# All attention scores from f16 high and low parts with 64-row contractions, two heads on the two halves of TensorE's array

## The chip, the core and the metric

The kernel runs on one core of a Trainium2 chip. A core has TensorE (PE, matrix products, with its weight loads as PEld), VectorE (DVE), ScalarE (ACT), GpSimd (POOL) and SyncE (SP, which issues the DMAs). Each runs its own list of instructions in order, and they wait for one another through semaphores. The metric is the time of one execution in microseconds on the device.

## What is computed

Two requests, 512 and 1024 tokens of width 1024, go through two layers with shared weights. In each layer a hidden row h gives, by one projection, the inputs of two groups of 8 heads. Group A (latent attention, here heads 0 to 7) has queries and keys of 64 plain and 32 rotary columns, the rotary key being one for all heads; group B (grouped-query attention, heads 8 to 15) has 64 columns, and two key heads for eight query heads.

```
qa = (rms_norm(q_lat, g_qa) @ w_uq).reshape(B, S, 8, 96)      # 64 plain, then 32 rotated
kv = (rms_norm(kv_lat, g_kva) @ w_ukv).reshape(B, S, 8, 128)  # 64 plain key, 64 value
ka = concatenate([k_nope, broadcast(rotate(k_rope, t))], -1)
qb = axial_rotate(rms_norm(qb, g_qn), row, col); kb = axial_rotate(rms_norm(kb, g_kn), row, col)
s = einsum(q, k) * scale;  p = softmax(s);  o = p @ v         # in float32, all keys
y = concatenate([oa * silu(z_a), ob * silu(z_b)]) @ w_out;  x = x + gate * y
```

## The kernel before

The work goes through four instances: layer 0 with 512 tokens, layer 0 with 1024, then the same for layer 1. Each instance has a **key stage** and a **query stage**, both over tiles of 128 tokens.

In the key stage (`key_step`, its rounds in the table `KEY_ROUNDS`) a tile's h is transposed (`h^T`, written by VectorE with scale and shift into `hT`), projected (`kv`), its latent normalised by GpSimd and turned (`kv^T`), and multiplied out (`kv_up0`, `kv_up1`) to plain keys and values. GpSimd rotates the rope key and the grouped keys. Finished key rows are turned (`k_a^T0`, `k_a^T1`, `k_b^T`) into `KTa` (96 rows, f32, one block a head) and `KTb` (f16 high and low parts).

In the query stage a tile takes 16 steps, one a head. A **step h** has on TensorE, in this order: `turn(h)` turns the head's probabilities into PSUM (4 transposes for each 512 keys); side rounds; `scores(h + 2)`; `mix(h)`, the products of probabilities and values (of the head before in the stages with 512 keys, where `delay` is 1); further side rounds. For the turned block ScalarE makes an f16 high part (`move_pt`, line 1166) and VectorE the low part (`move_pt`, line 1014), and `mix` waits for both. VectorE takes the maximum of the scores (`row_max`), ScalarE the exponential (`exponentials`, head h + 1 in step h).

**Side rounds** are the rest of the layer in pieces: the projections, transposes and gates of the next tile, and the output product of the last one. The tables `FINISH`, `GATE_A`, `GATE_B`, `PREPARE` and `TURN` give the step and whether it stands before or after the mix; `/0` and `/1` are two halves of one product. All of them use one PSUM bank, `SIDE`, which VectorE's copy sets free (`mm_free`). Heavy ones (z, q_b, q_lat, the output) are in steps 0 to 3, 6 to 8 and 10 to 13. Scores use two pairs of banks in turn, one head in each. A step takes its order on VectorE from `tile` at line 1038: with 1024 keys low part, side copy, maximum of h + 2; with 512 keys side copy, maximum of h + 2, low part.

Scores of group A are one f32 product over 96 rows for each 512 keys, those of group B two f16 products over 128 rows, 64 of high and 64 of low part:

```
if h < HEADS:
    last = product(out[:, keys], [QTa[0:QK, h, :]], [KTa[:, h, keys]])
else:
    last = product(out[:, keys], [QTb[:, j, :]] * 2, [KTb[:, a, j // 4, keys] for a in (0, 1)])
```

The program prints these functions here with the lines of the profile.

## Time and profile before

| | |
|---|---|
| median of 3 runs | 2576.42 us (2576.12 to 2578.54) |
| the profiled execution's span, first to last instruction | 2575.7 us |
| TensorE busy | 2396.8 us, 93% |
| VectorE busy | 1343.9 us, 52% |
| ScalarE busy | 974.0 us, 38% |
| GpSimd busy | 789.5 us, 31% |
| chain of work that ended last | PE 75%, DVE 15%, issue 5%, ACT 2% |
| mean granted clock of TensorE | 0.980 |

The chain is followed back from the last instruction to what released each piece. A matmul is shown as one record with start and length; records overlap by a tail, so the rate is read from start to start. An f32 matrix product has two records, an f16 product or a transpose one.

### The profile page before, as it was taken

Reading aid. Unit: us, or ns where it says so; the run is one execution under the profiler, and the core shown is the slowest. Engines: PE = TensorE matmul, PEld = TensorE weight load, DVE = VectorE, ACT = ScalarE, POOL = GpSimd, SP = SyncE. Lnnn points to the kernel's source line nnn. Section 1 sums busy time; section 2 is a strip of 40 time slices with the busy share of each in tenths; the row PEclk is TensorE's granted clock in tenths of the full one; section 3 lists DMA queues with packets and bytes.
Section 4 is the critical chain, followed back from the end, with each engine's and each line's share of the span. In section 5 each row is a group of like instructions: output and inputs, shape, how many; then the busy total and the mean of one; then the engine's idle time right before and its main releaser. Section 6 shows DMA issues by size and latency. Waiting matters only on the chain.

```text
span 2575.7 us, 44323 instructions
## 1 busy us (share of the span) xinstructions
PE 2396.8 (93%) x16106; PEld 1409.9 (55%) x16106; DVE 1343.9 (52%) x2390; ACT 974.0 (38%) x2202; POOL 789.5 (31%) x1325
## 2 busy tenths in 40 slices
PE   6689999899999999999989899979899999999997
PEld 1344554455566566666555455545556656656654
DVE  0444444375656565555545444537555556555563
ACT  0223333133444444444422333422344444444442
POOL 0454321274421231232116632237442123123210
PEclk9799999899999999999999999999999999999999
DMA  7621112121000000000242000023000000000001
GB/s 237 222 96 58 54 52 85 58 94 38 9 9 25 16 24 8 24 17 0 73 155 98 9 17 25 33 101 122 9 9 10 33 24 16 24 33 25 0 25 41
DMA packets 63228, 129.42 MB, mean 50 GB/s; under 512 B 6687, under 2 KB 31365, under 8 KB 63125
## 3 DMA queue, kind: packets, MB, share of 16 engines
q1 hardware_dynamic: 63128, 128.09, 14.3%
q8 instruction: 64, 1.05, 0.2%
q14 instruction: 36, 0.29, 0.0%
HBM read 115.44 MB, written 12.63 MB: 50 GB/s over the span
## 4 chain that ended last, share of the span: by engine, by line
PE 75%; DVE 15%; issue 5%; ACT 2%; POOL 1%; DMA 1%; DVEq 0%; SPq 0%; POOLq 0%; ACTq 0%
PE psum L577 58%; PE psum L567 10%; PE psum L770 6%; DVE region L1019 3%; DVE nmax L1002 3%; DVE hT L882 3%; ACT region L1171 1%; DVE region L977 1%; DVE region L1028 0%; DVE region L979 0%; POOL region L1225 0%; PE psum L571 0%; ACT region L1147 0%; DVE KTa L944 0%; DMA Wq<-in_w_ada 0%
## 5 line engine op out<-in xcount | busy, mean ns | idle before, releaser
L1171 ACT ACTIVATE region<-psum 128x512 f16<-128x512 f32 x640 | 353.5, 594 | 769.2 <-PE psum L567 769.2
L577 PE MATMUL psum<-Wq,hT 128*128 128x512 f32 (+1 forms) x1536 | 611.0, 544 | 1.6 <-DVE hT L882 0.6
L1019 DVE TENSOR_TENSOR region<-psum,region 128x512 f16<-128x512 f32 x640 | 415.6, 682 | 293.4 <-ACT region L1171 292.8
L567 PE MATMUL psum<-ident,region 128*128 128x128 f32 (+1 forms) x3208 | 436.9, 277 | 21.5 <-DVE Va L917 10.5
L1002 DVE TENSOR_REDUCE nmax<-psum 128x1 f32<-128x1024 f32 (+1 forms) x384 | 398.6, 1038 | 41.9 <-PE psum L577 41.1
L577 PEld LDWEIGHTS psum<-Wq,hT 128*128 128x128 f32 x1536 | 285.0, 191 | 245.5 <-issue 224.9
L567 PEld LDWEIGHTS psum<-ident,region 128*128 128x128 f32 (+1 forms) x3208 | 356.5, 140 | 105.7 <-issue 78.6
L577 PE MATMUL psum<-Wout,region 128*128 128x512 f32 x768 | 354.5, 607 | 8.5 <-DVE region L987 6.7
L577 PE MATMUL psum<-KTa,region 96*128 96x512 f32 x640 | 311.9, 603 | 18.6 <-DVE region L977 12.9
L1225 POOL TENSOR_TENSOR region<-region,rope_sb 128x64 f32<-128x64 f32 (+3 forms) x384 | 158.3, 434 | 337.7 <-DVE region L973 321.3
L1163 ACT ACTIVATE region<-psum,nmax,unscale 128x1024 f32<-128x1024 f32 (+1 forms) x192 | 204.4, 1064 | 141.7 <-DVE nmax L1005 141.3
L1225 POOL TENSOR_TENSOR rsum<-sums,v_scale 128x8 f32<-128x8 f32 x48 | 9.7, 203 | 775.0 <-ACT region L1163 775.0
L577 PEld LDWEIGHTS psum<-Wout,region 128*128 128x128 f32 x768 | 143.9, 194 | 163.4 <-issue 145.4
L1163 ACT ACTIVATE region<-psum,nmax 128x1024 f32<-128x1024 f32 (+1 forms) x192 | 186.9, 973 | 114.1 <-DVE nmax L1002 112.2
L770 PEld LDWEIGHTS psum<-Vb,region 128*128 128x128 f16 x3840 | 136.6, 98 | 120.1 <-DVE region L1019 50.1
L770 PEld LDWEIGHTS psum<-Va,region 128*128 128x128 f16 x3840 | 136.7, 98 | 112.7 <-DVE region L1019 53.9
L770 PE MATMUL psum<-Vb,region 128*128 128x64 f16 x3840 | 152.6, 194 | 26.2 <-DVE region L1019 13.4
L577 PE MATMUL psum<-KTb,region 128*128 128x512 f16 x640 | 169.5, 379 | 1.2 <-DVE region L961 1.2
L577 PE MATMUL psum<-region,hT 128*128 128x416 f32 x384 | 149.5, 545 | 20.5 <-DVE hT L882 20.3
L968 DVE SCALAR_TENSOR_TENSOR region<-region,psum 128x512 f32<-128x512 f32 x48 | 33.0, 688 | 251.7 <-ACT region L1147 251.7
L577 PEld LDWEIGHTS psum<-KTa,region 96*128 96x128 f32 x640 | 108.7, 192 | 93.5 <-issue 81.0
L770 PE MATMUL psum<-Va,region 128*128 128x64 f16 x3840 | 148.3, 193 | 10.6 <-DVE region L1019 5.9
(110 smaller groups left out, 2156.3 us busy)
## 6 DMA issues: line engine op xcount, KB each, us to landing
Wout<-in_w_out SPq DMA_DIRECT2D x8, 2048.0 KB, 11.9
Va<-in_w_ada SPq DMA_DIRECT2D x12, 1024.0 KB, 5.4
Wq<-in_w_in SPq DMA_DIRECT2D x6, 2048.0 KB, 14.3
xn<-x_after_layer SPq DMA_DIRECT2D x24, 512.0 KB, 3.3
Wq<-in_w_ada SPq DMA_DIRECT2D x5, 2048.0 KB, 13.4
xn<-in_x_sample SPq DMA_DIRECT2D x16, 512.0 KB, 3.3
x_after_layer<-region SPq DMA_DIRECT2D x12, 512.0 KB, 2.6
region<-x_after_layer SPq DMA_DIRECT2D x12, 512.0 KB, 3.3
```

Source lines behind the costliest of these rows:

```text
L567: return nc.tensor.transpose(out, in_, ident[0:n, 0:n])
L577: last = nc.tensor.matmul(out, lhsTs[k], rhss[k], start=k == 0, stop=k == n - 1)
L770: last = nc.tensor.matmul(out, PT[:, a, pt_block(h, S, c), :], v, start=c == 0 and a + b == 0, stop=c == NT - 1 and a == 1)
L882: last = nc.vector.tensor_scalar(hT[:, k, :], ps[:, j * P:(j + 1) * P], gs[:, m, k:k + 1], cols[:, 16 * m + k:16 * m + k + 1], ALU.mult, A ...
L968: last = nc.vector.scalar_tensor_tensor(out=half, in0=half, scalar=1.0, in1=ps, op0=ALU.add, op1=ALU.mult)
L977: last = nc.vector.tensor_copy(QTa[0:QK, 4 * c:4 * c + 4, :], blocks[0:QK])
L1002: last = nc.vector.reduce_max(nmax[:, h:h + 1], scores_buf(h, S), AX_X, negate=True)
L1019: nc.vector.tensor_tensor(PT[:, 1, pt_block(h, S, 4 * c):pt_block(h, S, 4 * c) + 4, :], psum[:, T_BANK + b, :].rearrange("p (c n) -> p c n ...
L1163: nc.scalar.activation(probs_buf(h, S), scores_buf(h, S), ACT.Exp, bias=nmax[:, h:h + 1], scale=scale, accum_out=sums[:, h:h + 1]).then_in ...
L1171: nc.scalar.activation(PT[:, 0, pt_block(h, S, 4 * c):pt_block(h, S, 4 * c) + 4, :], psum[:, T_BANK + b, :].rearrange("p (c n) -> p c n", ...
L1225: mul = lambda out, a, b: nc.gpsimd.tensor_tensor(out, a, b, ALU.mult)
```

## The change

Every score is now a sum of f16 products over 64 rows. The queries and keys of two heads stand on partitions 0 to 63 and 64 to 127, and for each term two matmuls follow each other, one on each half, into different banks. Group A has five terms for a pair of heads and 512 keys (high by high, high by low, low by high of the plain columns, and two for the rotary ones, whose rows hold the high and low parts together), group B three. `scores` runs once for a pair of heads, at odd steps, ahead of `turn(h)`. With 1024 keys a pair takes all four score banks; with 512 keys each head has one bank and pairs alternate. Group B's heads are paired as (0, 4), (1, 5) and so on (`column`).

The plain keys and queries of group A come out of the projection already transposed (the weights are the stationary operand in `kv_up0` and `q_up0`, four blocks of 128 columns each). What is left to turn is `k^T` (two transposes a key tile), `q_r^T` and `q_b^T` (four each a query tile), all f32. The high and low parts are then made from PSUM by ScalarE and VectorE; GpSimd no longer makes them. Scales for the f16 parts come from new maxima over `w_uq`, `w_ukv` and the rope columns at the start, and every maximum of scores is now multiplied by a scale. ScalarE's `x_square` and `x_scale` and GpSimd's `x_rstd` of the key stage come at the end of a key step. The final gain row is loaded once, and `w_uq` and `w_ukv` are loaded in strided parts. VectorE's order in a step changes, as in the diff.

```
-           10: "q_up1 |", 12: "q_a^T0 |", 14: "q_a^T1 |", 15: "q_b^T0 | q_b^T1"}
+           10: "q_up1 |", 12: "q_r^T |", 15: "q_b^T |"}
 TURN = {14: "| y_a^T"}
-LEFT_OVER = {5: "| q_b^T0@0 q_b^T1@0"}
+LEFT_OVER = {5: "| q_b^T@0"}
 ADA = {0: "ada0 |", 7: "ada1 |", 11: "| ada2"}
-KEY_ROUNDS = [("kv", 0, 5), ("kv^T", -1, 6), ("h^T0", 1, 0), ("h^T1", 1, 1), ("k_a^T0", -2, 2),
-              ("k_a^T1", -2, 3), ("k_b^T", -2, 4), ("kv_up0", -1, 7), ("kv_up1", -1, 6)]
+KEY_ROUNDS = [("k^T", -2, 2), ("kv", 0, 5), ("kv^T", -1, 6), ("h^T0", 1, 0), ("h^T1", 1, 1),
+              ("kv_up0", -1, 7), ("kv_up1", -1, 6)]
...
-        KTa = sb("KTa", [QK, HEADS, SMAX])
-        KTb = sb("KTb", [P, 2, KVH, SMAX], F16)
+        KTn = sb("KTn", [P, PAIRS, 2, SMAX], F16)
+        KTs = sb("KTs", [P, 4, SMAX], F16)
...
-            b = 2 * (h % 2)
-            return psum[:, b:b + 2, :].rearrange("p b n -> p (b n)")[:, 0:S]
+            b = 2 * (h % 2) if S == SMAX else h % 4
+            return psum[:, b:b + S // BANK, :].rearrange("p b n -> p (b n)")[:, 0:S]
...
+        def column(h):
+            return h if h < HEADS else HEADS + (h - HEADS) // 2 + PAIRS * (h % 2)
...
+                            if name == "kv_up0":
+                                for j in range(PAIRS):
+                                    last = product(ps[:, j * P:(j + 1) * P], [Wukv[:, j * P:(j + 1) * P]], [kvT])
+                            else:
+                                last = product(ps, [kvT], [Wukv[:, MIX:]])
+                        elif name == "k^T":
+                            pe.wait_ge(s["mm_free"], k_done)
+                            pe.wait_ge(s["k_ready"], b0 + t + 1)
+                            transpose(ps[:, 0:P], kv_row[odd][:, KV_KB:KV_VB])
+                            last = transpose(ps[:, P:2 * P], kr_row[odd].rearrange("p g d -> p (g d)"))
...
-                def scores(h, i, later):
-                    out = scores_buf(h, S)
-                    wait(pe, "exp_done", heads(b0, i, h - 2))
-                    if h in (0, 1, 4, 8):
+                def scores(pair, i, later):
+                    h = 2 * pair
+                    wait(pe, "exp_done", heads(b0, i, h - 1 if S == SMAX else h - 3))
+                    if pair in (0, 2, PAIRS):
                         pe.wait_ge(s["mm_free"], rounds.now() - later)
-                    j = h - HEADS
+                    if pair < PAIRS:
+                        terms = [(QTn[:, pair, 0, :], KTn[:, pair, 0, :]), (QTn[:, pair, 0, :], KTn[:, pair, 1, :]),
+                                 (QTn[:, pair, 1, :], KTn[:, pair, 0, :]), (QTr[:, pair, :], KTs[:, 1, :]), (QTr[:, pair, :], KTs[:, 3, :])]
+                    else:
+                        j = pair - PAIRS
+                        terms = [(QTb[:, j, 0, :], KTs[:, 0, :]), (QTb[:, j, 0, :], KTs[:, 2, :]), (QTb[:, j, 1, :], KTs[:, 0, :])]
                     for c in range(S // BANK):
                         keys = slice(c * BANK, (c + 1) * BANK)
-                        if h < HEADS:
-                            last = product(out[:, keys], [QTa[0:QK, h, :]], [KTa[:, h, keys]])
-                        else:
-                            last = product(out[:, keys], [QTb[:, j, :]] * 2, [KTb[:, a, j // 4, keys] for a in (0, 1)])
+                        for n, (qT, kT) in enumerate(terms):
+                            for b in range(2):
+                                half = slice(b * GD, (b + 1) * GD)
+                                last = nc.tensor.matmul(scores_buf(h + b, S)[:, keys], qT[half, :], kT[half, keys],
+                                                        start=n == 0, stop=n == len(terms) - 1)
                     last.then_inc(s["scores_ready"], 1)
...
+                        if h % 2:
+                            later = 0 if first else 1
+                            if h + 1 < 2 * HEADS:
+                                scores(h // 2 + 1, i, later)
+                            elif not last:
+                                scores(0, i + 1, later)
                         turn(h, i)
-                        side_first = delay or any("^T" in name or "_up" in name for name in before_mix)
-                        if side_first:
-                            for name in before_mix:
-                                side(name, i)
-                        later = 0 if first else 1
-                        if h + 2 < 2 * HEADS:
-                            scores(h + 2, i, later)
-                        elif not last:
-                            scores(h + 2 - 2 * HEADS, i + 1, later)
-                        if not side_first:
-                            for name in before_mix:
-                                side(name, i)
+                        for name in before_mix:
+                            side(name, i)
...
-            dve.wait_ge(s["v_weights_loaded"], 16 * 2 * DEPTH)
-            nc.vector.tensor_reduce(rinv[:, 0, 4:6], up_v, AX_XY, ALU.max, apply_absolute_value=True)
+            dve.wait_ge(s["v_weights_loaded"], 16 * 4 * DEPTH)
+            nc.vector.tensor_reduce(rinv[:, 0, 2:6].rearrange("p (l k) -> p l k", l=DEPTH), up_q, AX_X, ALU.max,
+                                    apply_absolute_value=True)
+            nc.vector.tensor_reduce(rinv[:, 0, 6:8], up_kv, AX_X, ALU.max, apply_absolute_value=True)
+            nc.vector.tensor_reduce(maxima[:, 8:10], in_r, AX_XY, ALU.max, apply_absolute_value=True)
...
-                    elif name in ("q_up0", "q_up1"):
-                        last = nc.vector.tensor_scalar(q_row[:, 4 * c:4 * c + 4, :],
-                                                       ps[:, 0:4 * QK].rearrange("p (h d) -> p h d", h=4),
-                                                       MLA_SCALE, None, ALU.mult)
-                    elif name in ("q_a^T0", "q_a^T1"):
-                        last = nc.vector.tensor_copy(QTa[0:QK, 4 * c:4 * c + 4, :], blocks[0:QK])
-                    elif name in ("q_b^T0", "q_b^T1"):
-                        last = nc.vector.tensor_copy(QTb[:, 4 * c:4 * c + 4, :], blocks)
+                    elif name == "q_up0":
+                        last = split(QTn[:, :, 0, :], QTn[:, :, 1, :], blocks, qk_scale[:, m, 0:1])
+                    elif name == "q_up1":
+                        last = nc.vector.tensor_scalar(qr_row, ps[:, 0:HEADS * ROPE].rearrange("p (h d) -> p h d", h=HEADS),
+                                                       qk_scale[:, m, 0:1], None, ALU.mult)
+                    elif name == "q_r^T":
+                        then(nc.vector.tensor_copy(QTr, blocks))
+                        last = nc.vector.scalar_tensor_tensor(out=QTr, in0=QTr, scalar=low_rows[:, :], in1=blocks,
+                                                              op0=ALU.mult, op1=ALU.add)
+                    elif name == "q_b^T":
+                        then(nc.vector.tensor_copy(QTb[:, :, 0, :], blocks))
+                        last = nc.vector.tensor_tensor(QTb[:, :, 1, :], blocks, QTb[:, :, 0, :], ALU.subtract)
...
-                    dve.wait_ge(s["scores_ready"], heads(b0, i, h))
-                    last = nc.vector.reduce_max(nmax[:, h:h + 1], scores_buf(h, S), AX_X, negate=True)
-                    if h >= HEADS:
-                        then(last)
-                        last = nc.vector.tensor_scalar(nmax[:, h:h + 1], nmax[:, h:h + 1], unscale[:, l:l + 1], None, ALU.mult)
-                    last.then_inc(s["max_ready"], 1)
+                    dve.wait_ge(s["scores_ready"], HEADS * (b0 + i) + h // 2 + 1)
+                    n = column(h)
+                    then(nc.vector.reduce_max(nmax[:, n:n + 1], scores_buf(h, S), AX_X, negate=True))
+                    by = unscale_a[:, m:m + 1] if h < HEADS else unscale[:, l:l + 1]
+                    nc.vector.tensor_scalar(nmax[:, n:n + 1], nmax[:, n:n + 1], by, None, ALU.mult).then_inc(s["max_ready"], 1)
                 def next_max(h, i, last):
-                    if h + 2 < 2 * HEADS:
-                        row_max(h + 2, i)
+                    if h < 2 * HEADS:
+                        row_max(h, i)
                     elif not last:
-                        row_max(h + 2 - 2 * HEADS, i + 1)
+                        row_max(h - 2 * HEADS, i + 1)
...
-                        if delay:
-                            for name in names[:early]:
-                                side(name, owner(name, i))
-                            next_max(h, i, last)
-                            move_pt(h, i)
-                        if h == HEADS:
+                        if h == HEADS and not delay:
                             outputs(0, i)
-                        if h == 0 and not first:
+                        if h == 0 and not first and not delay:
                             outputs(1, i - 1)
-                        if not delay:
-                            move_pt(h, i)
-                            for name in names[:early]:
-                                side(name, owner(name, i))
-                            next_max(h, i, last)
+                        if h % 2:
+                            next_max(h + 1, i, last)
+                        move_pt(h, i)
+                        for name in names[:early]:
+                            side(name, owner(name, i))
+                        if h == HEADS and delay:
+                            outputs(0, i)
+                        if h == 0 and not first and delay:
+                            outputs(1, i - 1)
+                        if h % 2:
+                            next_max(h + 2, i, last)
                         for name in names[early:]:
...
+                    if not isinstance(i, int) or i < NT:
+                        x_square(2 * b0 + i + 2)
+                        x_scale(2 * b0 + i + 2)
```

TensorE, layer 0, 1024 keys, first tile, steps 3 and 4 before, from `turn(3)` on: `ident,region` x8 is a turn, `KTa` the scores, `Wq,hT` half of z_b, `ident,xn` the transposes of h^T0, `Va` a mix.

```order
L567 MATMUL psum<-ident,region 128x128 x8
L577 MATMUL psum<-KTa,region 128x512 x2
L577 MATMUL psum<-Wq,hT 128x512 x4
L770 MATMUL psum<-Va,region 128x64 x24
L567 MATMUL psum<-ident,region 128x128 x8
L567 MATMUL psum<-ident,xn 128x128 x4
L577 MATMUL psum<-KTa,region 128x512 x2
L770 MATMUL psum<-Va,region 128x64 x24
```

The same place after, from the scores of step 3 to those of step 5.

```order
L760 MATMUL psum<-KTn,region 128x512 x6
L760 MATMUL psum<-KTs,region 128x512 x4
L582 MATMUL psum<-ident,region 128x128 x8
L588 MATMUL psum<-Wq,hT 128x512 x4
L789 MATMUL psum<-Va,region 128x64 x24
L582 MATMUL psum<-ident,region 128x128 x8
L582 MATMUL psum<-ident,xn 128x128 x4
L789 MATMUL psum<-Va,region 128x64 x24
L760 MATMUL psum<-KTn,region 128x512 x6
L760 MATMUL psum<-KTs,region 128x512 x4
```

The scores have moved from between turn and mix to the place ahead of the turn, once for two steps.

VectorE at the same place before (1024 keys): `region` x2 is the low part of a turned block, 968 the gate z_b, TENSOR_REDUCE the maximum, 882 the copy of h^T0.

```order
L1019 TENSOR_TENSOR region<-psum,region 128x512 x2
L968 SCALAR_TENSOR_TENSOR region<-region,psum 128x512
L1002 TENSOR_REDUCE nmax<-psum 128x1
L1019 TENSOR_TENSOR region<-psum,region 128x512 x2
L882 TENSOR_SCALAR hT<-psum,gs,cols 128x128 x4
L1002 TENSOR_REDUCE nmax<-psum 128x1
```

And after, steps 3 and 4:

```order
L1045 TENSOR_REDUCE nmax<-psum 128x1
L1047 TENSOR_SCALAR nmax<-nmax,unscale_a 128x1
L1060 TENSOR_TENSOR region<-psum,region 128x512 x2
L1005 SCALAR_TENSOR_TENSOR region<-region,psum 128x512
L1045 TENSOR_REDUCE nmax<-psum 128x1
L1047 TENSOR_SCALAR nmax<-nmax,unscale_a 128x1
L1060 TENSOR_TENSOR region<-psum,region 128x512 x2
L900 TENSOR_SCALAR hT<-psum,gs,cols 128x128 x4
```

Step 3 now has two maxima, one ahead of its low parts and one behind the gate; step 4 has none.

## Rows read from the trace of the kernel before

**Rows 1.** The page: busy us, share of the span, instructions.

```profile
PE 2396.8 (93%) x16106; PEld 1409.9 (55%) x16106; DVE 1343.9 (52%) x2390; ACT 974.0 (38%) x2202; POOL 789.5 (31%) x1325
```

**Rows 2.** Busy us of each engine by stretch, granted clock, DMA share, GB/s.

```profile
400.00:600.00 200.00, 181.89 (x839) 100.58 (x837) 100.14 (x240) 52.69 (x141) 78.21 (x207) 0.96 0.24 83
...
880.00:972.40 92.40, 91.92 (x715) 57.06 (x714) 52.54 (x81) 41.77 (x87) 21.08 (x29) 1.00 0.05 17
1493.00:1566.00 73.00, 70.29 (x442) 40.24 (x441) 35.76 (x68) 27.91 (x74) 21.80 (x31) 1.00 0.09 30
```

**Rows 3.** Timeline (start us, us, engine), GpSimd's gate power, once for each group.

```profile
961.39 1.64 POOL L1386 TENSOR_TENSOR rsum<-rsum,minus_one 128x8 f32<-128x8 f32 x1
...
1053.81 1.64 POOL L1386 TENSOR_TENSOR rsum<-rsum,minus_one 128x8 f32<-128x8 f32 x1
...
1553.97 1.65 POOL L1386 TENSOR_TENSOR rsum<-rsum,minus_one 128x8 f32<-128x8 f32 x1
...
1626.21 1.65 POOL L1386 TENSOR_TENSOR rsum<-rsum,minus_one 128x8 f32<-128x8 f32 x1
```

**Rows 4.** Timeline, 1024 keys, TensorE in step 5.

```profile
905.34 1.07 PE L567 MATMUL psum<-ident,region 128*128 128x128 f32 x8
...
906.69 1.88 PE L577 MATMUL psum<-KTa,region 96*128 96x512 f32 x4
...
908.41 0.86 PE L770 MATMUL psum<-Va,region 128*128 128x64 f16 x24
...
909.11 1.07 PE L567 MATMUL psum<-ident,region 128*128 128x128 f32 x8
```

**Rows 5.** Timeline, 1024 keys, last tile, step 14, where no scores are left.

```profile
1316.05 1.07 PE L567 MATMUL psum<-ident,region 128*128 128x128 f32 x8
1316.16 1.21 DVE L1002 TENSOR_REDUCE nmax<-psum 128x1 f32<-128x1024 f32 x1
...
1316.72 1.08 ACT L1171 ACTIVATE region<-psum 128x512 f16<-128x512 f32 x2 [3.63 <-PE psum L567]
1317.40 0.21 DVE L1005 TENSOR_SCALAR nmax<-nmax,unscale 128x1 f32<-128x1 f32 x1
1317.54 1.27 DVE L1019 TENSOR_TENSOR region<-psum,region 128x512 f16<-128x512 f32 x2
1317.69 1.21 ACT L1163 ACTIVATE region<-psum,nmax,unscale 128x1024 f32<-128x1024 f32 x1
...
1318.27 1.12 PE L770 MATMUL psum<-Vb,region 128*128 128x64 f16 x24 [1.16 <-DVE region L1019]
1318.78 0.21 ACT L1163 ACTIVATION_READ_ACCUMULATOR region<-psum,nmax,unscale 128x1 f32 x1
...
1319.23 0.96 PE L567 MATMUL psum<-ident,region 128*128 128x128 f32 x7
```

**Rows 6.** Timeline, f16 scores over 128 rows and the next product.

```profile
910.01 1.03 PE L577 MATMUL psum<-KTb,region 128*128 128x512 f16 x4
...
910.88 1.46 PE L577 MATMUL psum<-Wq,hT 128*128 128x256 f32 x6
```

**Rows 7.** Timeline, key stage, h^T written and the next kv.

```profile
509.06 2.63 DVE L882 TENSOR_SCALAR hT<-psum,gs,cols 128x128 f32<-128x128 f32 x8
...
511.74 0.62 PE L577 MATMUL psum<-region,hT 128*128 128x416 f32 x1 [0.50 <-DVE hT L882]
```

**Rows 8.** Groups by line (busy us, mean ns; idle before, releaser).

```profile
L987 DVE TENSOR_TENSOR region<-psum,region 128x512 f32<-128x512 f32 x48 | 33.2, 691 | 213.0 <-PE psum L577 204.4 <-DMA region<-x_after_layer 8.6
```

**Rows 9.** Timeline, 512 keys, exponential, copy, maximum, low part.

```profile
438.27 0.78 ACT L1163 ACTIVATE region<-psum,nmax,unscale 128x512 f32<-128x512 f32 x1
...
439.04 0.69 DVE L1002 TENSOR_REDUCE nmax<-psum 128x1 f32<-128x512 f32 x1
439.04 0.59 ACT L1171 ACTIVATE region<-psum 128x512 f16<-128x512 f32 x1
...
439.90 0.68 DVE L1019 TENSOR_TENSOR region<-psum,region 128x512 f16<-128x512 f32 x1
```

**Rows 10.** Timeline, start, a maximum over weights.

```profile
67.40 2.28 DVE L871 TENSOR_REDUCE maxima<-Va 128x2 f32<-128x2048 f32 x1
```

296 lines of the change are left out of this document (162 added, 134 removed), and 3 rows, old and new, of the table DRAIN_ROUNDS.

## The prediction

> **What bounds the kernel now.** I read the page first, then the busy time of each engine by stretch, then the timeline of a few steps. Of the 2575.7 us span TensorE is busy 93% [rows 1]. By stretch [rows 2], a middle query tile of 1024 keys (880.0 to 972.4) has TensorE busy 91.9 of 92.4 us; one of 512 keys (1493 to 1566) 70.3 of 73. So TensorE's own work is the limit in the long tiles, and nearly so in the short ones. The gate of a tile gives its period: 961.39 to 1053.81 is 92.4 us, 1553.97 to 1626.21 is 72.2 us [rows 3]. There are 16 tiles of 1024 keys and 8 of 512, so every microsecond in a tile counts 16 or 8 times.
>
> How it stays full is in [rows 4]. In one step TensorE turns a head's probabilities (905.34 to 906.25, 0.91), does a side round, computes the scores of the head two ahead (906.69 to 908.41: 1.72 us for 4 records, 0.43 each), then mixes the values (908.41 to 909.11, 0.70). The scores stand between turn and mix. That matters, since the mix needs the turned block copied by ScalarE and its low part made by VectorE. [rows 5] shows a step with no scores left: turn at 1316.05, ScalarE's copies from 1316.72, VectorE's low parts from 1317.54, mix at 1318.27 and next work at 1319.23. The step takes 3.18 us for 1.6 us of TensorE work. (VectorE's maximum stands ahead of the low parts there, as it will at odd steps; without it they would start some 0.2 sooner.)
>
> **Scores.** An f32 product of 512 columns is two records of 0.43, so a latent-attention head and 512 keys cost 0.86. Four f16 records take 0.87 [rows 6], 0.215 each, so a grouped-query head costs 0.43. There are 160 pairs of heads by 512 keys of each kind (4 pairs x (4 + 16) x 2 layers). After, a pair needs 10 or 6 f16 records of half height. If the two halves run at once, that is 5 or 3 times 0.215: 1.075 for 1.72, and 0.645 for 0.86. Saved: 160 x (0.645 + 0.215) = 138 us. No row has a 64-row matmul. The price of a couple lies between one record (0.215) and two in a row (0.43), and at the upper end the scores cost 10 x 0.215 = 2.15 for 1.72 and 1.29 for 0.86, 138 us more than now. I take the lower end: the halves read different partitions and write different banks, and the mix's records [rows 5, 6] show loads and matmuls of f16 keeping pace with far shorter records than these. A third cost is bounded too: going over to half height and back may leave the array empty for up to a record's tail, 0.16 us (the mix is shown as ending 0.16 after the next record starts, 908.41 + 0.86 against 909.11 [rows 4]); 192 pair calls x 2 x 0.16 = 61 us at most, 0 at least. I take 0, since after every scores block TensorE soon waits anyway, and keep 61 for the range.
>
> The Trainium skill, TensorEngine Tiling (Array Packing), section Theoretical Speedup, gives up to 2x for a contraction of 64 rows or less; its section Key Properties says a change of tiling mode drains the engine. By the first the sum stands as above, by the second the 61 us would be due. No row here shows either.
>
> **Transposes and projections.** Per query tile go 8 f32 and 8 f16 transposes, and 8 f32 come: at 0.11 (8 in 0.91 [rows 4]) and 0.06 that is 0.5 us saved. The projections stream the same columns: up to 1 us a tile more if the shorter f32 records wait for weights, 0 if not; I take 0. Per key step 0.9 us of transposes goes, but I book nothing. There kv starts when VectorE has written h^T (509.06 + 2.63, kv at 511.74 [rows 7]), and that copying cannot start before the previous kv ends, whatever the transposes do. GpSimd loses its k_dup work and x_rstd moves behind its key work; I see about 0.8 us slack and book 0.
>
> **What the new order costs, 1024 keys.** This is the step that decides. The scores of a pair now stand ahead of turn(h) at odd h. Between turn and mix stands nothing but a side round, and steps without a heavy one wait as in [rows 5]. A pair fills all four score banks, so the next needs both exponentials done. VectorE does at odd h: maximum of h+1, low parts of h, side copy, maximum of h+2.
> I work in time after the end of a pair's scores, with: turn 0.87; ScalarE's copies from 0.67 after the turn starts (0.45 for four transposes, 0.2 until a result counts), done at 1.26 and 1.84; low parts 0.68 and 1.28; maximum 1.21 + 0.21 and its hand-over, 1.45; exponential 1.30 with its read [rows 5]; side copy 0.69 [rows 8]; half a side product (8 records) 3.44; mix half 0.35.
> Odd step, no side: maximum done 1.65, low parts 2.33 and 2.93, mix ends 3.33 where 1.57 would do: 1.76 lost. Even step after it: turn at 3.33, low parts 1.94 and 2.6 later, mix ends 6.3: 1.4 lost.
> Odd step with z_b/1: mix ends 5.01 at no loss, but the product's result counts from 4.5, ScalarE's tanh (0.6) and VectorE's copy end at 5.8, so the maximum of the next head ends 7.29, the low parts of the even step 7.97 and 8.57, and its mix 8.97; TensorE's work would have ended at 7.03. Lost 1.94.
> In the same way, from each pair's scores to the next: steps 1-2 14.9 us, 3-4 11.1, 5-6 10.6, 7-8 13.1, 9-10 13.1, 11-12 14.1, 13-14 10.1, 15-0 13.7. In 15-0 outputs(1) and the q_b^T copies too stand ahead of the low parts. In 1-2, 9-10 and 11-12 a side round also waits for bank SIDE, since its copy now waits behind the low parts. Sum 100.8, of which TensorE's work is 82.3. The same prices put the work of a tile of before at 90 where it measures 92.4, so I add half of that gap, 1.2: 102.0. **+9.6 us a tile.** At first and last tiles, with fewer sides (the last took 80.7 before by the same gates), the same working gives about +8. In all 12 x 9.6 + 4 x 8 = 147 us.
>
> **512 keys.** Here a pair has its own banks, but VectorE and ScalarE now form one ring: maximum(h+1), exponential(h+1), copy(h), low part(h), maximum(h+2). ScalarE's copy of h stands behind the exponential of h+1, and the maximum of h+2 behind the low part of h. One turn of it is 0.92 + 0.05 + 0.77 + 0.60 + 0.05 + 0.68 + 0.05 = 3.1 us a head [rows 9]; before, maximum(h+2) stood ahead of the low part and nothing closed the ring. A light step of TensorE's work is half of the 3.7 us of [rows 4], so it grows by 1 us and more; sides add their own copies to the ring, and SIDE's release waits for it. Followed step by step through a tile it gives 85.9 where 73 is now (between the 72.2 of [rows 3] and 73 of [rows 2]): +13 on 4 middle tiles, about +8 on 4 outer ones, 84 us. With less locking than I count, the sum of the larger of TensorE's work and the ring's in each step, 73.3, is the lower end: +0.
>
> **Start.** New maxima over w_uq and w_ukv: 128x2048 takes 2.28 [rows 10], so a 3072-wide and a second 1024-wide part add about 5 us ahead of GpSimd's reduction, and the first x_rstd stands behind that. The scales add 2 x 1.7. I take 8; 0 if hidden, 15 if the four more loads are late.
>
> **Sum.** 2575.7 + 147 + 84 + 8 = 2814.7; the median is 0.7 above the span: **2815 us**, 9% slower. The saved 138 us is inside the tile times: lost to waits is about 380.
>
> **Rivals.**
> *The saving survives.* If VectorE and ScalarE run ahead of TensorE as they do now (VectorE is busy only 52.5 of 92.4 us in a long tile [rows 2]), the waits stay as they are: 2576 - 138 - 12 + 8 = 2434 us. It decides where the low parts end before turn and side do, that is below 0.9 us after the turn starts; [rows 5] has 2.2 to the start of the mix. Against it: that row, and the ring. Half of it, the waits of [rows 5] alone (10 steps a long tile, 12.9 us, less 7.4 saved) and the lower end for 512 keys, gives 2576 + 88 + 8 = 2672.
> *The halves run one after the other.* Then 13.8 us a long tile and half of 6.9 a short one on top: 2815 + 221 + 28 = 3064. For it: no row. Against it: nothing shared but the sequencer.
> *The clock falls.* TensorE would be busy 82% of a long tile. In 400 to 600 us, at 182 of 200, the granted clock is 0.96 [rows 2]; at that level 82 us of work costs 3.3 more, 62 the short tile 2.5: 2888.
>
> **Chances.** Forecast 0.70, its own range 2670 to 2960 (lower end the compulsory waits, upper end 61 for draining, some 85 for couples dearer than one record or a lower clock). Serial halves 0.12, saving survives 0.13, clock 0.05. Leaving out only the surviving saving and tails: 2660 to 3070. A measurement tells 0.2% from nothing here. Faster 0.14, same 0.02, slower 0.84.
>
> **What would show it.** In the changed trace a long tile takes about 102 us from gate to gate, with TensorE idle some 18 in it, mostly before mixes and released by VectorE's low parts; a short one about 86. A couple of half-height records starts every 0.215 us. Key steps take no longer or shorter. I am wrong if mixes start within 1.5 us of their turn in steps without a heavy side, if the ring's turn in short tiles is below 2.5 us, or if couples take 0.43.

## The result, and the profile after

The changed kernel takes 2952.23 us at the median (2951.11 to 2954.73) against 2576.27 us (2575.71 to 2578.54) for the kernel before on the same chip. The ratio is 1.1458, with a 95% interval from 1.1442 to 1.1475. The profiled execution spans 2950.2 us where before it was 2575.7, so 374.5 us have to be found. The forecast was 2815, its range 2660 to 3070. The sign and the main mechanism held, and the size was 137 us short.

The first line is the page's busy time for the changed kernel, to be read against [rows 1]. The two lines after it are from its chain that ended last.

```profile
PE 2437.7 (83%) x17386; PEld 1417.0 (48%) x17386; DVE 1386.1 (47%) x2505; ACT 1019.6 (35%) x2250; POOL 712.7 (24%) x1208
...
PE 61%; DVE 22%; issue 10%; ACT 4%; POOL 3%; DMA 1%; DVEq 0%; SPq 0%; POOLq 0%; ACTq 0%
PE psum L588 42%; PE psum L760 10%; DVE nmax L1045 7%; DVE region L1060 5%; PE psum L582 5%; PE psum L789 4%; DVE hT L900 2%; ACT region L1222 1%; POOL region L1276 1%; ACT region L1197 1%; DVE nmax L1047 1%; ACT region L1214 1%; DVE region
```

TensorE was busy 93% of the span and is busy 83% now. Its busy time did not even fall: it rose by 41 us, although a pair of heads now has less arithmetic to stream. VectorE holds 22% of the chain, above all with maxima (L1045) and low parts (L1060).

The busy time of each engine by stretch, with the granted clock, is next (the columns are those of [rows 2]; a clock of 1.00 is 2.4 GHz, 0.50 is 1.2 GHz, and a value between is the mean of a stretch that holds both). The first stretch is a middle tile of 1024 keys in layer 0, the second one in layer 1, and the third a middle tile of 512 keys in layer 1.

```profile
1300.50:1402.80 102.30, 89.31 (x784) 54.34 (x783) 55.43 (x90) 42.95 (x87) 19.43 (x27) 1.00 0.03 10
...
2718.80:2824.60 105.80, 91.85 (x786) 56.15 (x782) 56.76 (x91) 43.98 (x89) 20.15 (x29) 0.97 0.03 11
...
1770.80:1867.10 96.30, 78.59 (x469) 43.49 (x466) 39.39 (x76) 28.51 (x73) 20.14 (x29) 0.88 0.03 11
```

The long tile is 102.3 us where [rows 3] gives 92.4. The forecast for it was 102.0. TensorE is idle 13.0 us in it, where it was idle 0.5 before. The short tile is 96.3 us where [rows 3] gives 72.2 and the forecast said 86. The granted clock in it is 0.88, and it was 1.00 before [rows 2].

The timeline of two steps without a heavy side round in that long tile shows where the 13 us go (start, duration, engine; the bracket is the idle time before and what ended it):

```profile
1300.80 0.82 PE L760 MATMUL psum<-KTn,region 64*128 64x512 f16 x6
...
1302.54 0.59 PE L760 MATMUL psum<-KTs,region 64*128 64x512 f16 x4
...
1303.06 1.53 PE L582 MATMUL psum<-ident,region 128*128 128x128 f32 x12
...
1305.30 1.12 PE L789 MATMUL psum<-Vb,region 128*128 128x64 f16 x24 [0.71 <-DVE region L1060]
...
1306.54 1.09 PE L582 MATMUL psum<-ident,region 128*128 128x128 f32 x8
1307.08 1.21 DVE L1045 TENSOR_REDUCE nmax<-psum 128x1 f32<-128x1024 f32 x1
...
1308.93 0.69 DVE L1069 TENSOR_TENSOR region<-psum,region 128x512 f32<-128x512 f32 x1 [0.39 <-issue]
1309.54 1.28 DVE L1060 TENSOR_TENSOR region<-psum,region 128x512 f16<-128x512 f32 x2
...
1310.28 1.12 PE L789 MATMUL psum<-Va,region 128*128 128x64 f16 x24 [2.65 <-DVE region L1060]
```

The 20 half-height records of a pair and 1024 keys take 2.26 us (1300.80 to 1303.06) with no gap shown. Then the mix at 1305.30 waits for a low part. In the next step the mix waits 2.65 us, since VectorE takes the maximum of the second head of the pair (1307.08) and a product with the gate (1308.93) ahead of the low parts at 1309.54. Over the tile (TensorE's waits, total, times, longest):

```profile
PE psum L789 <- DVE region L1060: 10.5, 9, 2.7
PE psum L588 <- DVE region L1016: 0.9, 1, 0.9
PE psum L588 <- DVE region L952: 0.8, 1, 0.8
```

The 374.5 us by stage, from GpSimd's second gate power of a tile to the next such mark. The column on the right is the experiment before_pairs, told below.

| stretch | before | after | before_pairs |
|---|---|---|---|
| start, first key stage, half a tile | 230.2 | 250.8 | 237.6 |
| three intervals of 512 keys, layer 0 | 232.8 | 293.2 | 288.9 |
| next key stage, with the tile's edges | 218.8 | 238.6 | 227.9 |
| seven intervals of 1024 keys, layer 0 | 637.5 | 714.7 | 717.2 |
| next key stage | 161.1 | 176.6 | 168.5 |
| three intervals of 512 keys, layer 1 | 203.9 | 270.5 | 259.4 |
| next key stage | 215.4 | 237.3 | 226.9 |
| seven intervals of 1024 keys, layer 1 | 644.9 | 738.7 | 737.8 |
| end | 31.0 | 29.9 | 30.8 |

### The profile page after: what moved, and what is told of

It reads as the page before. It is cut to its first block, busy times and chain, and to the rows that moved or that the text cites. A ratio compares the mean times of both kernels' runs of the same rounds, so it can differ in the third digit from the quotient of the medians.

```text
span 2950.2 us, 46850 instructions
## 1 busy us (share of the span) xinstructions
PE 2437.7 (83%) x17386; PEld 1417.0 (48%) x17386; DVE 1386.1 (47%) x2505; ACT 1019.6 (35%) x2250; POOL 712.7 (24%) x1208
## 4 chain that ended last, share of the span: by engine, by line
PE 61%; DVE 22%; issue 10%; ACT 4%; POOL 3%; DMA 1%; DVEq 0%; SPq 0%; POOLq 0%; ACTq 0%
PE psum L588 42%; PE psum L760 10%; DVE nmax L1045 7%; DVE region L1060 5%; PE psum L582 5%; PE psum L789 4%; DVE hT L900 2%; ACT region L1222 1%; POOL region L1276 1%; ACT region L1197 1%; DVE nmax L1047 1%; ACT region L1214 1%; DVE region L1023 1%; DVE region L1016 1%; POOL rinv L1295 1%
## 5 line engine op out<-in xcount | busy, mean ns | idle before, releaser
L1045 DVE TENSOR_REDUCE nmax<-psum 128x1 f32<-128x1024 f32 (+1 forms) x384 | 399.7, 1041 | 627.4 <-PE psum L760 627.4
L588 PE MATMUL psum<-Wq,hT 128*128 128x512 f32 (+1 forms) x1536 | 661.7, 581 | 30.5 <-DVE region L1023 15.0
L1060 DVE TENSOR_TENSOR region<-psum,region 128x512 f16<-128x512 f32 x640 | 416.6, 683 | 233.3 <-ACT region L1222 233.2
L582 PE MATMUL psum<-ident,region 128*128 128x128 f32 x3064 | 450.5, 287 | 84.8 <-ACT region L1214 34.3
L582 PEld LDWEIGHTS psum<-ident,region 128*128 128x128 f32 x3064 | 345.4, 145 | 213.0 <-issue 132.4
L588 PEld LDWEIGHTS psum<-Wq,hT 128*128 128x128 f32 x1536 | 303.6, 206 | 284.8 <-issue 233.0
L1214 ACT ACTIVATE region<-psum,nmax,unscale_a 128x1024 f32<-128x1024 f32 (+1 forms) x192 | 204.0, 1062 | 271.1 <-DVE nmax L1047 270.7
L789 PE MATMUL psum<-Va,region 128*128 128x64 f16 x3840 | 165.3, 197 | 114.2 <-DVE region L1060 108.8
L760 PE MATMUL psum<-KTs,region 64*128 64x512 f16 x1600 | 223.6, 388 | 0.5 <-DVE region L997 0.5
L789 PEld LDWEIGHTS psum<-Vb,region 128*128 128x128 f16 x3840 | 137.9, 99 | 144.8 <-DVE region L1060 103.1
L760 PE MATMUL psum<-KTn,region 64*128 64x512 f16 x960 | 139.7, 399 | 16.0 <-DVE region L1016 10.4
L1294 POOL TENSOR_TENSOR rinv<-stat,eps 128x1 f32<-128x1 f32 (+2 forms) x120 | 24.2, 202 | 507.4 <-ACT junk L1130 491.9
L900 DVE TENSOR_SCALAR hT<-psum,gs,cols 128x128 f32<-128x128 f32 x384 | 128.0, 401 | 17.9 <-PE psum L582 17.8
## 6 DMA issues: line engine op xcount, KB each, us to landing
Wq<-in_w_in SPq DMA_DIRECT2D x6, 2048.0 KB, 11.7
Wq<-in_w_ada SPq DMA_DIRECT2D x5, 2048.0 KB, 13.8
```

What stands on the lines that cost most here:

```text
L582: return nc.tensor.transpose(out, in_, ident[0:n, 0:n])
L588: last = nc.tensor.matmul(out, lhsTs[k], rhss[k], start=k == 0, stop=k == n - 1)
L760: last = nc.tensor.matmul(scores_buf(h + b, S)[:, keys], qT[half, :], kT[half, keys], start=n == 0, stop=n == len(terms) - 1)
L789: last = nc.tensor.matmul(out, PT[:, a, pt_block(h, S, c), :], v, start=c == 0 and a + b == 0, stop=c == NT - 1 and a == 1)
L900: last = nc.vector.tensor_scalar(hT[:, k, :], ps[:, j * P:(j + 1) * P], gs[:, m, k:k + 1], cols[:, 16 * m + k:16 * m + k + 1], ALU.mult, A ...
L1045: then(nc.vector.reduce_max(nmax[:, n:n + 1], scores_buf(h, S), AX_X, negate=True))
```

## Experiments: is it the order or the arithmetic

**The order alone, without the change's arithmetic.** This is the experiment that matters most. It takes the kernel before, keeps its scores as they were, computes them in pairs, and gives VectorE the changed kernel's order too. (With 512 keys it keeps its two score buffers, where the changed kernel has four.)

```diff
-                        turn(h, i)
-
-                        side_first = delay or any("^T" in name or "_up" in name for name in before_mix)
...
-                        if h + 2 < 2 * HEADS:
-                            scores(h + 2, i, later)
...
+                        for g in (h + 1, h + 2) if h % 2 else ():
+                            if g < 2 * HEADS:
+                                scores(g, i, later)
+                            elif not last:
+                                scores(g - 2 * HEADS, i + 1, later)
+                        turn(h, i)
+                        for name in before_mix:
+                            side(name, i)
...
+                        if h % 2:
+                            next_max(h - 1, i, last)
+                        move_pt(h, i)
+                        for name in names[:early]:
+                            side(name, owner(name, i))
...
+                        if h % 2:
+                            next_max(h, i, last)
```

> The kernel before, with its own full-height scores, transposes and projections, but in the changed kernel's order: at odd h TensorE computes the scores of h+1 and h+2 together ahead of turn(h), and VectorE takes their maxima and puts the side copies behind the low parts as in the changed kernel. Nothing is saved, only the order is paid. Pair theory (the waits come from tying two heads' scores together, whatever they cost): the changed kernel's 13 us of idle TensorE in a 1024-key tile come back here, 92.4 to 104 to 107; the 512-key tiles go from 72.5 to 90 to 97, with a granted clock below 0.95; in all 16 x 13 + 8 x 20 = 370 more, 2900 to 2990. Rival (the waits come because the half-height scores are shorter and so cover less): the order alone costs under 3 us a tile, 2580 to 2640.

Measured: 2896.93 us, ratio 1.1257 [1.1239, 1.1276], just under the range that the pair theory gave and some 260 over the rival's. So 321 us, most of the loss of the changed kernel, come back with nothing but the order. The long tiles of layer 0 (103.7 to 103.9) and the middle short tiles of layer 1 (93.5 and 91.3) lie in or near what the pair theory gave; the short tiles of layer 0 (102.7 and 101.9) lie above it. The long tile by stretch, and TensorE's waits in it:

```profile
1273.20:1376.90 103.70, 94.86 (x714) 57.71 (x714) 53.27 (x81) 41.57 (x87) 21.05 (x29) 1.00 0.03 10
```

```profile
PE psum L770 <- DVE region L1014: 7.7, 9, 1.3
```

Nine mixes wait here too, 7.7 us in all. Set beside the changed kernel this shows what became of the saving. In the same order, the half-height scores cut TensorE's busy time of a long tile from 94.86 to 89.31, so 5.6 us are truly saved (the forecast counted 6.9 and 0.5 for transposes). But the tile is only 1.4 us shorter (103.7 to 102.3), and the idle time is 13.0 where it is 8.8. **Four of the 5.6 us that the arithmetic saves turned into waiting.** That fits a period set by the work of VectorE and ScalarE between a pair's scores and its mixes. Over seven long intervals little or nothing is left of the saving (the table: 714.7 for 717.2 in layer 0, 738.7 for 737.8 in layer 1).

**Scores back between turn and mix.** The cover could be at fault by its place.

```diff
+                        if not delay:
+                            turn(h, i)
                         if h % 2:
...
                                 scores(0, i + 1, later)
-                        turn(h, i)
+                        if delay:
+                            turn(h, i)
```

(VectorE then makes the low part of h ahead of the maximum of h+1 in these tiles.)

> The changed kernel, with the scores of the next pair in the 1024-key tiles placed after turn(h) instead of ahead of it at odd h (between turn and mix, as before the change), and the low part of h ahead of the maximum of h+1 on VectorE there. My own step-by-step account says that the wait only moves: the mix at odd steps no longer waits (1.8 us x 7 less), but the scores themselves now wait for the probabilities' copy and the exponentials come later by the turn; within 1.5 us of 102.4 a long tile: 2925 to 2975. Rival, 'scores between turn and mix are the cover that was lost': 6 to 8 us less a long tile, 16 tiles: 2820 to 2860.

Measured: 2941.01 us, ratio 1.1427 [1.1408, 1.1447]. A middle long tile takes 102.4 us as it did. The step-by-step account was right and the rival wrong: putting the cover back in its old place only moves the wait. In that tile five mixes wait 6.1 us for low parts, where nine waited 10.5, but two turns now wait 3.7 us for exponentials. Together with before_pairs this points to what was lost: scores came at every step and now come at every second one.

**The mix one head later.** Long tiles get a second buffer for the turned probabilities, so a mix has the next turn, and at odd steps the scores, as cover. (This and the two kernels after it hold the two repairs of the next sections. In long tiles the edit also puts VectorE's product with the gate behind the low parts.)

```diff
-        PT = part(region2, SMAX).bitcast(F16).rearrange("p (a c n) -> p a c n", a=2, c=SMAX // P)
+        PT = sb("PT", [P, 2, 2 * SMAX // P, P], F16)
...
-            return c + (h % 2 * S // P if 2 * S <= SMAX else 0)
+            return c + h % 2 * S // P
...
-                        if h or delay == 0 or not first:
-                            mix(h - delay, i)
+                        if h or not first:
+                            mix(h - 1, i)
```

> The two repairs, and in 1024-key tiles a second buffer for the turned probabilities, so that TensorE mixes head h-1 after turning h (as the 512-key tiles do already). Theory (a 1024-key tile's 10.5 us in 9 waits of mixes for low parts are what the order of pairs costs): the low parts get the next scores or the last mix as cover, the waits fall to a third, and the tile goes from 102.4 to 94 to 97: 16 x 7 = 110 less than with the two repairs, 2700 to 2740. Rival (the wait moves: turn(h+1) needs the two transpose banks, which the low parts of h release, so TensorE waits one place earlier): within 2 us a tile of 102.4, 2800 to 2850.

Measured: 2719.95 us, ratio 1.0563 [1.0546, 1.0581]. That is 114 us less than with the two repairs alone, and in the range of the theory. Middle long tiles take 96.5 or 98.2, at the upper end of its 94 to 97 and above. No wait for a low part is left in the one from 1217.2 to 1315.4. TensorE's waits in it show what is late instead:

```profile
PE psum L760 <- ACT region L1216: 2.2, 2, 1.4
PE psum L588 <- DVE region L1016: 2.0, 1, 2.0
PE psum L582 <- ACT region L1216: 1.9, 2, 1.0
PE psum L588 <- DVE region L1023: 1.7, 1, 1.7
PE psum L588 <- DVE region L1008: 1.2, 1, 1.2
PE psum L588 <- DVE region L952: 0.8, 1, 0.8
```

**Side copies ahead of the low parts in long tiles too.** 5.7 of those 9.8 us are waits for bank SIDE, so this looked like the next gain.

```diff
-                        if delay:
-                            for name in names[:early]:
-                                side(name, owner(name, i))
+                        for name in names[:early]:
+                            side(name, owner(name, i))
                         move_pt(h, i)
```

> The kernel with the mix one head late in 1024-key tiles too and both repairs, and in 1024-key tiles VectorE's side copies go ahead of the low parts as well. There TensorE still waits 5.7 us a tile for the release of bank SIDE (1.99, 1.74, 1.15 and 0.76) and 4.1 for exponentials. SIDE theory: the 5.7 shrink to 1 to 2, and the low parts that come 0.69 later are still covered by the mix and the scores: 94 to 95 from gate to gate where it is 98.2 and 96.5 now; 16 x 3 = 50 less than 2720, 2660 to 2690. Rival (the low parts release the transpose banks for the next turn, so TensorE waits there instead): within 1 us a tile, 2705 to 2735.

Measured: 2748.47 us, ratio 1.0675 [1.0657, 1.0693], 28 us **slower**. A long tile takes 99.4 us. The waits for SIDE shrank to 2.5 (1.1, 1.0, 0.2 and 0.2), as expected, but the turns now wait for their banks, which the low parts release (TensorE's waits, the same view):

```profile
PE psum L582 <- DVE PT L1060: 6.8, 6, 1.4
```

The rival had the right place and not its size. The repair that helps the short tiles hurts the long ones.

**Both maxima ahead too.** This adds to the last kernel:

```diff
                             next_max(h + 1, i, last)
-                            if delay:
-                                next_max(h + 2, i, last)
+                            next_max(h + 2, i, last)
...
-                        if h % 2 and not delay:
-                            next_max(h + 2, i, last)
```

> The same, and at odd steps of 1024-key tiles both maxima of a pair ahead of the low parts too, as in the repaired 512-key tiles. Theory: the exponential of the second head comes earlier by the low parts (1.28) and the wait of the scores for it (1.38 and 0.81) goes, while the low parts of h come 1.4 later and have 0.9 (turn) and 0.7 (mix) of cover before turn(h+1) needs their banks: about even, within 1 us a tile of the kernel with the sides ahead, 2650 to 2700. If the exponentials are what is late in steps without heavy sides, 1 to 2 us a tile less, 2630 to 2660; if the banks are, 1 to 2 more, 2690 to 2720.

Measured: 2836.06 us, ratio 1.1015 [1.0996, 1.1033]. Long tiles take 103.7 to 105.6, and the turns' wait for the banks grew (TensorE's waits in a tile of 105.6 us):

```profile
PE psum L582 <- DVE PT L1060: 9.4, 6, 2.7
```

It is 6.2 us a tile slower than the kernel with the sides ahead, where "about even" was expected. Of these, 2.9 are more idle time and 3.3 more busy time (91.5 for 88.1 us), at a granted clock of 0.97 where that kernel has 1.00. The clock stands at 0.50 in two stretches of the tile, the first from 1267.6 to 1271.0, behind a turn that had waited 2.71 us. The price of a low part that comes 1.4 us later was thus in part a price of the clock, which the expectation left out.

## Experiments: the short tiles and the clock

**The ring of VectorE and ScalarE.** The forecast had a ring of 3.1 us a head, which closes because the maximum of h+2 stands behind the low part of h. Such a round can be seen: two maxima start 3.05 us apart (1721.45 and 1724.50), with exponential, copy and low part between.

```profile
1721.45 0.69 DVE L1045 TENSOR_REDUCE nmax<-psum 128x1 f32<-128x512 f32 x1 [0.68 <-PE psum L760]
...
1722.51 0.78 ACT L1214 ACTIVATE region<-psum,nmax,unscale 128x512 f32<-128x512 f32 x1 [5.43 <-DVE nmax L1047]
...
1723.28 0.58 ACT L1222 ACTIVATE region<-psum 128x512 f16<-128x512 f32 x1
...
1723.89 0.69 DVE L1060 TENSOR_TENSOR region<-psum,region 128x512 f16<-128x512 f32 x1 [1.50 <-ACT region L1222]
...
1724.50 0.68 DVE L1045 TENSOR_REDUCE nmax<-psum 128x1 f32<-128x512 f32 x1
```

To open it, VectorE takes both maxima of a pair before the low part, in short tiles:

```diff
                         if h % 2:
                             next_max(h + 1, i, last)
+                            if delay:
+                                next_max(h + 2, i, last)
                         move_pt(h, i)
...
-                        if h % 2:
+                        if h % 2 and not delay:
                             next_max(h + 2, i, last)
```

> The changed kernel, with one thing moved in the 512-key tiles: at the odd step of a pair VectorE takes the maximum two heads ahead before the low part, so that VectorE and ScalarE no longer form one ring with the low part in it. Ring theory: the ring of 3.05 us a head (maxima from 1721.45 to 1724.50 after the change) sets the short tiles, so they fall from 97 (third quarter) and 104 us (first quarter) to some 82 to 90, and the granted clock of 1600 to 2000 us, now 0.85, rises, since TensorE waits less; 8 tiles x 10 to 15 us = 80 to 120 us, so 2830 to 2870. Rival, the clock alone: the short tiles are long because the clock is at 0.85 whatever the order, and they stay within 3 us of 97: 2930 to 2950. Rival, the SIDE bank: its copy still stands behind the low parts and takes the ring's place, half of the gain: about 2900.

Measured: 2877.31 us, ratio 1.1174 [1.1156, 1.1193], so 75 us less. The short tiles of layer 1 went from 97.0 and 96.3 to 81.6 and 84.3 us, and their clock from 0.89 and 0.88 to 0.96 and 0.94. Layer 1 came close to the 82 to 90 us that the ring theory gave. Layer 0 did not: its short tiles went from 104.7 and 103.6 to 93.7 and 95.6. The total ended 7 us above the theory's range.

With the side copies ahead of the low parts as well:

```diff
+                        if delay:
+                            for name in names[:early]:
+                                side(name, owner(name, i))
                         move_pt(h, i)
-                        for name in names[:early]:
-                            side(name, owner(name, i))
+                        if not delay:
+                            for name in names[:early]:
+                                side(name, owner(name, i))
```

> As the kernel with the ring open, and in the 512-key tiles the side copies too stand ahead of the low parts again, as they did before the change. Ring theory: little more than the open ring gives, within 2 us a short tile of it. SIDE theory: TensorE's next side round no longer waits for the copy behind the low part; 3 to 6 us a short tile more than the open ring alone, 24 to 48 us less in all. Against both: with side copies ahead the low parts and so the mixes come later (0.69 us a copy), and the time is the same or up to 2 us a tile longer.

Measured: 2850.61 us, ratio 1.1072 [1.1054, 1.1091], 27 us less again and within what the SIDE theory said. A short tile of layer 1 is now 78.2 us:

```profile
1701.30:1779.50 78.20, 68.61 (x463) 38.54 (x464) 38.78 (x76) 27.76 (x73) 20.18 (x30) 1.00 0.04 13
```

Held against the row of the changed kernel above (96.30 us, 78.59 busy, clock 0.88) this splits the 18.1 us. **8.1 us were idle time of TensorE, and 10.0 us were more busy time for the same work.** The second part is the clock. In the changed kernel's tile it stands at 0.50 in four stretches (from 1773.2, 1790.3, 1810.7 and 1851.7), and the sum of their rows is 23.85 us, of which TensorE is busy 20.59:

```profile
sum 23.85, PE 20.59 PEld 10.96 DVE 8.97 ACT 3.82 POOL 3.91; mean PE 5.15 PEld 2.74 DVE 2.24 ACT 0.95 POOL 0.98
```

The same work at twice the clock would take 10.3 us less, by my estimate. With less waiting the clock is 1.00.

**The ring in the kernel before.** If the low part ahead of the next maximum were enough, it would do the same harm there.

```diff
-                            next_max(h, i, last)
                             move_pt(h, i)
+                            next_max(h, i, last)
```

> The kernel before, with one thing moved in the 512-key tiles: VectorE makes the low part of h ahead of the maximum of h+2, which closes the ring maximum, exponential, copy, low part. Ring theory: 3.05 us a head and the sides' copies on top; the short tiles go from 72 to 84 or more, and the clock, now 0.96 to 1.00, falls there; 8 tiles x 10 to 20 us = 80 to 160, so 2655 to 2735. Rival, the ring needs the scores of pairs (both heads' maxima tied to one block of scores): single heads keep their slack, under 3 us a tile: up to 2600.

Measured: 2593.27 us, ratio 1.0067 [1.0050, 1.0084]. The middle short tiles of layer 1 take 72.9 and 72.8 us, where they took 73.5 and 72.2. The ring theory as the forecast told it falls here, and the time is in the rival's range. That one swap costs 16 us in all (12 in the profiled execution), mostly in the last short tile of each layer (4.1 and 5.3 more) and the key stage behind it (3.5 in layer 1). A ring of 3.05 us a head is 49 us in a tile of 16 heads. It does no harm in this kernel, where scores lie ready two heads ahead and the side copies go first. before_pairs, with pairs of scores and side copies behind, has short tiles of 93.5 and 91.3 us. There TensorE's longest waits in the second one are for side copies to release their bank (L972 and L966):

```profile
PE psum L567 <- DVE region L972: 2.6, 1, 2.6
PE psum L577 <- DVE region L972: 2.6, 1, 2.6
PE psum L577 <- DVE region L966: 2.5, 1, 2.5
```

## Experiments: the half-height matmuls themselves

**Both halves on the same rows.** The second head's scores are computed from the first head's rows, so the two matmuls of a couple can't overlap.

```diff
-                                half = slice(b * GD, (b + 1) * GD)
+                                half = slice(0, GD)
```

> The changed kernel, but both matmuls of a couple take rows 0 to 63 of the queries and keys (the second head's scores are computed from the first head's rows, so its part of the output is another). The halves can then not run at once. Theory (concurrent halves after the change): each record costs 0.215 at the full clock, so 64 (4 x 10 + 4 x 6, of two matmuls) couples a 512-key tile at 0.215 more. That is 13.8 us more in a 1024-key tile where TensorE is the limit, less where it waits anyway; 6.9 or less in a short one; as upper end 16 x 13.8 + 8 x 6.9 = 276, I expect 150 to 276 more: 3100 to 3225. Rival, the halves already run one after the other: no change, 2950; twenty records that take 2.27 us would then take 2.27 still.

Measured: 3270.2 us, ratio 1.2687 [1.2661, 1.2712], 318 us more. The 20 records that took 2.26 us now take 4.42, as TensorE's timeline shows (1436.21 to 1440.63):

```profile
1436.21 1.47 PE L760 MATMUL psum<-KTn,region 64*128 64x512 f16 x6
...
1439.68 1.02 PE L760 MATMUL psum<-KTs,region 64*128 64x512 f16 x4
1440.63 1.53 PE L582 MATMUL psum<-ident,region 128*128 128x128 f32 x12
```

That is 0.221 a record in a row and 0.113 as half of a couple, so the halves do run at once in the changed kernel, and the rival of serial halves is out. The total went past the upper end that I had set (276), for the clock fell as well: a long tile of 123.1 us shows 0.93, with TensorE busy 110.9 us of it. At 1.00 that would be 103.1, by my estimate, which is the 89.3 of the changed kernel and the 13.8 that were expected.

**One full-height matmul for a couple.** It goes to the two heads' banks in turn, so the scores mix both heads' rows.

```diff
-                            for b in range(2):
-                                half = slice(b * GD, (b + 1) * GD)
-                                last = nc.tensor.matmul(scores_buf(h + b, S)[:, keys], qT[half, :], kT[half, keys],
-                                                        start=n == 0, stop=n == len(terms) - 1)
+                            last = nc.tensor.matmul(scores_buf(h + n % 2, S)[:, keys], qT, kT[:, keys],
+                                                    start=n < 2, stop=n >= len(terms) - 2)
```

> The changed kernel, but each couple of 64-row matmuls is replaced by one 128-row matmul that goes to the two heads' banks in turn (so the scores are of both heads' rows together, another output). The stream of columns is the same if the halves run at once, half as many records, and TensorE never goes over to half height and back. Theory 'going over is free': the same time, 2940 to 2960. Rival 'the array drains at each change': up to 192 x 2 x 0.16 = 61 us less, 2890. Rival 'twice the matmuls to issue costs TensorE': 20 records in 2.27 against 10 x 0.215 = 2.15, so 0.12 x 160 x 0.8 = 15 us less.

Measured: 2928.09 us, ratio 1.1350 [1.1331, 1.1369], 24 us less. That is below the 2940 to 2960 of the first theory, and nearest to the third, which had 15 us less; it is far from the 61 of a drain at each change. Its ten records take 2.16 us in the timeline (1294.61 to 1296.77):

```profile
1294.61 0.81 PE L758 MATMUL psum<-KTn,region 128*128 128x512 f16 x3
...
1296.34 0.59 PE L758 MATMUL psum<-KTs,region 128*128 128x512 f16 x2
1296.77 1.47 PE L582 MATMUL psum<-ident,region 128*128 128x128 f32 x12
```

So a block of couples costs 0.10 us more than the same stream at full height, with going over to half height and back in it; I had 0.32 as the most that the changes alone could cost. A middle tile of 1024 keys takes 102.3 us from gate to gate in layer 0 (1088.1 to 1190.4) and 105.8 in layer 1, as in the changed kernel. The Trainium skill, TensorEngine Tiling (Array Packing), section Theoretical Speedup, gives up to 2x for such contractions, and these runs agree: 4.42 against 2.26. Its section Key Properties says that a change of tiling mode drains the engine; here all of it together is at most the 0.10 us. By the stretches of the table, 13 of the 24 us lie in the long tiles (the second and third intervals of layer 0 take 102.0 and 102.2 us where the changed kernel has 104.9 and 103.7), 5 in the short tiles of layer 1 and 4 in the key intervals. No run shows their cause.

## Experiments: the key stages

**x_rstd back in its place.** In the changed kernel h^T of a key step waits for xn, and that for GpSimd's x_rstd (L1295), which stands behind the keys' rope work (timeline):

```profile
612.53 1.15 ACT L1139 ACTIVATE xn<-xn,rinv 128x1024 f32<-128x1024 f32 x1 [3.89 <-POOL rinv L1295]
...
613.74 1.09 PE L582 MATMUL psum<-ident,xn 128*128 128x128 f32 x8 [0.64 <-ACT xn L1139]
...
625.42 1.04 PE L582 MATMUL psum<-ident,xn 128*128 128x128 f32 x8
```

A key step takes 11.7 us here (613.74 to 625.42), and the next one 10.6. The experiment moves one call:

```diff
+                        x_rstd(2 * b0 + t + 2)
                         if r == 0
...
                             .then_inc(s["k_ready"], 1)
-                        x_rstd(2 * b0 + t + 2)
```

> The changed kernel, with GpSimd's x_rstd of the tile two ahead put back ahead of its rope work in the key stages, as before the change. Theory: the key steps of 10.6 to 11.7 us (h^T waits xn, which waits x_rstd) return to 10.0 to 10.1; three key stages are 15 to 19 us longer than before, so 15 to 50 us less: 2900 to 2937. Rival, the clock: the key stages are longer by TensorE's clock of 0.85 to 0.90 around them, and the order on GpSimd changes nothing: 2945 to 2955.

Measured: 2926.36 us, ratio 1.1364 [1.1345, 1.1383], 26 us less. The steps are 9.9 us apart again, and ScalarE idles 0.94 and not 3.9 us before xn (timeline):

```profile
604.36 1.15 ACT L1139 ACTIVATE xn<-xn,rinv 128x1024 f32<-128x1024 f32 x1 [0.94 <-POOL rinv L1295]
607.66 1.04 PE L582 MATMUL psum<-ident,xn 128*128 128x128 f32 x8
...
617.57 1.04 PE L582 MATMUL psum<-ident,xn 128*128 128x128 f32 x8
```

**Both repairs together**, x_rstd and the open ring with the sides ahead:

> The changed kernel with two repairs together: in 512-key tiles both maxima of a pair and the side copies ahead of the low parts, and in key stages GpSimd's x_rstd ahead of its rope work. If they are independent, the gains add up: 2952 - 102 - 26 = 2824, 2815 to 2830. If the key stages gained because of the clock alone, which the first repair has raised already, 2840 to 2850.

Measured: 2834.3 us, ratio 1.1008 [1.0989, 1.1026]. It is 16 us under the ring's repair alone and not 26, between the two expectations (10 us above the one, 6 below the other). The rest of the gain did not lie in the key steps. With x_rstd back alone the three key intervals of the table fell to 231.4, 174.2 and 230.0, which is 17 of the 26 us.

## Why the prediction was right, and where it fell short

**Right: the sign, the long tile, the couples.** "+9.6 us a tile" measured 10.0 in the later middle tiles of layer 0 (102.4 for 92.4) and 9.8 to 12.5 in the first three (103.7 to 104.9), and most of a middle tile's waits are before mixes and ended by low parts (10.5 of 12.2 us). A couple every 0.215 us measured 0.226. Draining at 0 was near enough: 0.10 us a block is the most it can be, of 0.32. That the saving would not survive was right, and before_pairs shows why. The inner shares were less good: TensorE idles 13.0 us, not 18, and is busy 89.3, not some 84, of which some 3 us aren't work (below). That the tile came out within half a microsecond is therefore in part luck, since two errors cancelled. (The eight stretches of the forecast add up to 100.7, not 100.8, which changes nothing.)

**Short: long tiles of layer 1.** There the excess was 12.4 us a tile (105.8 for 93.4). By the stretches above a tile there holds 2.5 us more busy time than one of layer 0, at a clock of 0.97, and 1.0 more idle time. A tile of layer 1 is 3.4 us longer than one of layer 0, and all of that lies in one place, the first steps of the tile. From the end of one pair's scores to the next pair's, TensorE takes 15.2 us (2719.64 to 2734.87), where the tile of layer 0 shown above takes 11.8 (1303.06 to 1314.85). In TensorE's and VectorE's timeline:

```profile
2725.08 1.28 DVE L1076 SCALAR_TENSOR_TENSOR region<-region,rinv,g_final_row 128x1024 f32<-128x1024 f32 x1
2726.22 1.97 PE L582 MATMUL psum<-ident,region 128*128 128x128 f32 x8 [3.22 <-issue]
2728.75 1.68 PE L789 MATMUL psum<-Va,region 128*128 128x64 f16 x24 [0.56 <-DVE region L1060]
2730.24 4.70 PE L588 MATMUL psum<-Wq,hT 128*128 128x512 f32 x8
```

TensorE idles 3.22 us for which the profile shows no cause, and the 8 records of a gate product behind it take 4.70 where 3.60 to 3.70 is usual. The granted clock there stands at its lower level (a stretch, with the columns of [rows 2]):

```profile
2725.50:2732.30 6.80, 5.49 (x35) 3.90 (x36) 2.84 (x4) 3.42 (x6) 0.75 (x2) 0.50 0.41 149
```

It is the only such stretch in the tile, so the 2.5 us of busy time are one piece at 1.2 GHz. The gap without a cause isn't needed for it. full_rows has no such gap and the same 105.8 us, with 15.0 us from scores to scores (2698.65 to 2713.67): there the mix itself waits, and the clock is at 0.50 from 2705.5 to 2712.2 (and once more, later in the tile):

```profile
2706.72 1.46 PE L787 MATMUL psum<-Va,region 128*128 128x64 f16 x24 [3.40 <-DVE region L1058]
```

In layer 0 the same mix waits 2.65 us (1310.28) and the clock stays at 1.00. What layer 1 adds here is VectorE's product for the final rows, 1.28 us (L1076), in front of the low parts. lag_long has that product too, but cover for its low parts, and its middle tiles take the same 96.5 or 98.2 us in both layers. The likeliest account is therefore that this product makes the longest wait of the tile longer and that the clock falls with it. No run was aimed at it, so that is argued and not shown, and what the 3.22 us are stays open.

**Wrong: the step on 512 keys.** Two terms of it failed. The mechanism was too simple: the low part ahead of the next maximum closes a ring, but alone that ring costs nothing in middle tiles (before_ring). In before_pairs the pairs of scores and the side copies behind the low parts come with it; no run tells the share of each. And the clock had a chance of 0.05 and a price of 2.5 us a short tile at 0.96; measured it is 0.88 and 10.0 us. Without these 10.0 us the tile would be at 86.3, close to the 86 of the forecast. The mistake was to make the clock a rival, as if it came or not by itself. In this tile it rose as the waits shrank (0.88, then 0.94 in ring_open and 1.00 in ring_open_sides), so it belonged to the waits that the forecast itself had put there.

**Wrong: the key stages at 0.** The "0.8 us slack" of x_rstd was not there. The key stages gained 16 to 22 us each where 0 was booked. Of these 57 us, 28 are there in before_pairs too (the intervals hold the edges of tiles), and 17 went when x_rstd was put back. If the two add up, the other 12 are open.

**Short: the start.** 8 us was booked, and the first gate power comes 16.6 us later (203.8 for 187.2). The added maxima cost what was counted, some 5 us: from the product with shift_max to the maximum over rinv VectorE takes 10.3 us (60.92 to 71.24), and before the change 5.4 (64.51 to 69.91). The largest in VectorE's timeline:

```profile
62.69 3.35 DVE L883 TENSOR_REDUCE rinv<-KTn 128x4 f32<-128x3072 f32 x1
```

But VectorE writes the first h^T only 1.8 us later than before (82.90 for 81.14). The order of pairs gives 2.7 of the rest (before_pairs has its first gate at 189.9). Some 12 us lie in the first key stage and the first half tile. The granted clock of the whole stretch up to the second gate power is 0.85 for 0.92. I have not split them further.

The sum by kind of tile: the forecast had 147 for long tiles and 84 for short ones, without edges. The intervals of the table give 171 (77 and 94) and 127 (60 and 67), and 57 and 21 for key stages and the start, less 1 at the end: 375.

## What to carry to other kernels

When TensorE is 93% busy because every wait on another engine is covered by its next piece of work, the cover can be worth more than the arithmetic, as it was here: first ask which piece stands in which gap, then what it costs. Doing two heads' scores at once halves the number of gaps that can be covered, and an order for the other engines that suits one shape of tile (side copies first, in 512-key tiles: 27 us less) can be wrong for another (in 1024-key tiles: 28 us more). And waits should be priced together with what they do to the clock, since in the short tiles that was the larger half.

## What the runs showed of the hardware

- Two 64-row matmuls on the two halves of the array, into two banks, run at the same time: 20 records of 512 columns in 2.26 us, against 4.42 when both use the same rows. Twice the records and the change of height cost 0.10 us a block.
- Waits make busy time as well as idle time. The same arithmetic is 91.92 us of TensorE in a long tile of the kernel before and 94.86 in before_pairs, both at a clock of 1.00: 2.9 us that count as busy and are no work. Part of it can be seen in the mixes. One of 24 records takes 0.86 us where nothing waits and 1.12 behind a wait, since its second half waits once more, for the second low part, 0.60 us after the first:

```profile
1305.90 0.41 PEld L789 LDWEIGHTS psum<-Vb,region 128*128 128x128 f16 x12 [0.19 <-DVE region L1060]
```

- The granted clock had a mean of 0.88 in tiles in which TensorE was busy 82% and waited in many short pieces. That is full speed with stretches at 0.50 between, as in the four above. In the tile before, 16 records of a product took 5.41 us after a wait of 1.83, where 3.72 is usual, and from 1715.2 to 1718.5 the clock was 0.50:

```profile
1714.89 5.41 PE L588 MATMUL psum<-Wq,hT 128*128 128x256 f32 x16 [1.83 <-DVE hT L900]
...
1715.20:1718.50 3.30, 3.30 (x9) 2.59 (x8) 1.14 (x3) 1.36 (x3) 1.66 (x2) 0.50 0.00 0
```

- It is not the busy share alone that decides: a long tile of the changed kernel has 1.00 with TensorE busy 89.3 of 102.3 us, and one of one_half has 0.93 with 110.9 of 123.1. Nor is it the longest single wait: the clock fell behind the 1.83 us above and stayed at 1.00 through the 2.65 us of a long tile. What makes the difference isn't shown by any run here.
- None of these kernels beats the one before. The nearest of those with half-height scores, lag_long, is 5.6% slower. Its long tiles have 88.4 us of TensorE busy time in 98.2, so even without any wait they could win some 4 us a tile against 92.4.
